# Wider instructions in the LRU window of a two-layer hybrid trunk, filler tiles moved ahead of its convolutions, and VectorE's copies between its units

**Profile.** How to read it: one execution, slowest core, us unless ns; L and a number is a source line. 1 busy time by engine, 2 the same in 40 slices (tenths; PEclk the granted TensorE clock), 3 DMA queues, 4 the chain that set the end, 5 groups by cost and what they waited for, 6 DMA issues and landing times.

```text
span 2393.7 us, 49865 instructions; the slowest of 8 cores (2376.2 to 2393.7 us)
## 1 busy us (share of the span) xinstructions
PE 2149.3 (90%) x20202; PEld 1019.5 (43%) x20456; DVE 1115.0 (47%) x1485; ACT 958.3 (40%) x1415; POOL 233.2 (10%) x327
## 2 busy tenths in 40 slices
PE   1787988899999899999999878799999999999997
PEld 0333434444444444444443333344444444444444
DVE  2359982127655422322151999411656563232315
ACT  2678862233333422222155989223233252222211
POOL 2011210000001011111001012000000101111000
PEclk9999999999999999999999999999999999999998
DMA  9646561242463565446346034222334422322222
GB/s 204 89 54 87 76 93 20 37 62 34 61 153 46 71 72 72 73 75 89 49 128 84 8 51 61 37 37 42 48 54 124 76 49 39 53 37 33 37 31 106
DMA packets 163983, 158.57 MB, mean 66 GB/s; under 512 B 27952, under 2 KB 146096, under 8 KB 163760
## 3 DMA queue, kind: packets, MB, share of 16 engines
q0 software_dynamic: 146480, 123.05, 37.6%
q1 hardware_dynamic: 17280, 32.31, 4.3%
HBM read 265.79 MB, written 12.62 MB: 116 GB/s over the span
## 4 chain that ended last, share of the span: by engine, by line
PE 79%; DVE 7%; issue 7%; ACT 4%; DMA 2%; DVEq 0%; POOL 0%; ACTq 0%; POOLq 0%
PE ps L497 45%; PE ps L781 9%; PE ps L636 9%; PE ps L510 8%; PE ps L682 3%; DMA ws<-w_mod 2%; PE ps L541 1%; PE ps L601 1%; PE ps L600 1%; DVE X L1270 1%; DVE X L1296 1%; DVE AM L1251 1%; PE ps L557 1%; PE ps L478 1%; DVE X L1319 1%
## 5 line engine op out<-in xcount | busy, mean ns | idle before, releaser
L497 PE MATMUL ps<-hT,ws 128*128 128x512 bf16 x4997 | 1158.6, 382 | 63.8 <-issue 18.2
L497 PEld LDWEIGHTS ps<-hT,ws 128*128 128x128 bf16 x5184 | 498.6, 98 | 661.5 <-issue 93.9
L1019 ACT ACTIVATE AM<-ps,dpl 128x512 f32<-128x512 f32 x192 | 131.8, 687 | 402.9 <-PE ps L497 399.0
L636 PE MATMUL ps<-AM,ws 128*128 128x512 bf16 x950 | 239.9, 382 | 6.7 <-DVE AM L1341 6.2
L781 PE MATMUL ps<-AM,ws 128*128 128x512 bf16 (+1 forms) x1116 | 232.8, 367 | 9.9 <-issue 4.4
L1437 DVE SCALAR_TENSOR_TENSOR AM<-ps,ppt,AM 128x512 bf16<-128x512 f32 x132 | 93.0, 746 | 279.8 <-ACT AM L1092 279.8
L1092 ACT ACTIVATE AM<-ps,ppt 128x512 f32<-128x512 f32 x132 | 83.6, 684 | 328.1 <-PE ps L510 328.1
L1428 DVE CAST AM<-ps 128x512 bf16<-128x512 f32 x132 | 90.8, 689 | 167.4 <-PE ps L497 167.4
L781 PEld LDWEIGHTS ps<-AM,ws 128*128 128x128 bf16 x1144 | 112.4, 99 | 126.5 <-issue 13.2
L510 PE MATMUL ps<-AM,dg 32*32 32x512 bf16 x7680 | 139.0, 380 | 11.9 <-issue 10.5
L636 PEld LDWEIGHTS ps<-AM,ws 128*128 128x128 bf16 x960 | 94.4, 98 | 121.1 <-issue 9.3
(11 more groups left out here) (135 smaller groups left out, 2054.3 us busy)
## 6 DMA issues: line engine op xcount, KB each, us to landing
ws<-w_in POOLq DMA_DIRECT2D x32, 1024.0 KB, 11.6
ws<-w_mod POOLq DMA_DIRECT2D x24, 1024.0 KB, 11.9
ws<-ffn_up POOLq DMA_DIRECT2D x22, 1024.0 KB, 9.9
X<-xS SPq DMA_DIRECT2D x4, 2048.0 KB, 18.3
ws<-ffn_down POOLq DMA_DIRECT2D x8, 1024.0 KB, 10.2
xkeep<-X SPq DMA_DIRECT2D x3, 2048.0 KB, 7.3
X<-xkeep SPq DMA_DIRECT2D x3, 2048.0 KB, 16.9
X<-xP SPq DMA_DIRECT2D x2, 2048.0 KB, 15.0
```

Of the source, the lines that this page charges most:

```text
L497: i = h.matmul(out, lhsT=ws[:, k, jj * 128:(jj + 1) * 128], rhs=hT[:, k, cols(b)], start=k == 0, stop=k == 7)
L636: i = h.matmul(ps[:, i_, :], lhsT=lhs, rhs=rhs, start=k == 0, stop=k == nk - 1)
L1019: h.activation(out=tgs[s], in_=ps[:, bankF("g", l, br, m, b), :], func=AF.Tanh, bias=dcol(l, "hbg", br * 8 + m, 1), scale=0.5).then_inc(*M ...
```

**Starting point.**

- time, median of 3 runs: 2439.98 us (2387.69 to 2465.28)
- the profiled execution's own time, and its span: 2395.36 us, 2393.7 us
- spans of the 8 cores in it: 2376.2 to 2393.7 us
- TensorE matmul busy: 2149.3 us (90%)
- VectorE, ScalarE busy: 1115.0 us (47%), 958.3 us (40%)
- chain that ended last: PE 79%, DVE 7%, issue 7%, ACT 4%, DMA 2%

**Computes.**

```
# two layers; the same weights for context (x_prompt) and latents (x_sample)
h = rmsnorm(x, p["norm1_g"]) * (1 + sc1) + sh1
z = h @ p["w_in"]
zx, zg, zf, zc, zs, zgate = split(z)
xc = dwconv1d(zx, p["lru_conv_w"], p["lru_conv_b"], LRU_PAD)       # A: bidirectional RG-LRU, 8 blocks of 128
for each direction:
    r = sigmoid(block_diag(xc, wa, ba)); i = sigmoid(block_diag(xc, wx, bx))
    log_a = -8 * r * softplus(-lam); a = exp(log_a)
    u = sqrt(-expm1(2 * log_a)) * (i * xc)
    h_t = a_t * h_(t-1) + u_t                                      # scan over time
y_a = (gelu(zg) * (h_f + h_b)) @ p["lru_out"]
y_b = fft2(zf).real @ p["fourier_out"]                             # B: channels and time
za, zb = split(zc)                                                 # C: conformer convolution, 31 taps
y_c = silu(layernorm(dwconv1d(za * sigmoid(zb), ...))) @ p["conf_out"]
y_d = (bs * dwconv1d(cs * xs, ...)) @ p["sc_out"]                  # D: short gated convolution
merged = sum(sigmoid(zgate + b_gate) * [y_a, y_b, y_c, y_d])
x = x + g1 * (merged @ p["w_o"])
# then a gated FFN with a 3x3 (latents) or 1x3 (context) depthwise convolution between up and down
```

**Modification.** The three block convolutions go in the order 0, 1, 2, so that their banks lie side by side, and ScalarE writes xb and x32 with one instruction of 1536 columns each instead of two each. For the context unit, ScalarE's square and square root and VectorE's gated input and its product take both directions in one instruction of 1024 columns instead of two of 512. In column 2 of the table, fillers come before the next chunk's convolution in TensorE's order instead of after it, and the table now has a tile there or ahead of it in more of the steps. VectorE does the fillers of columns 0 and 1 (the copies of st1) ahead of the context's gated input and no longer at the end of the step. The first three gate tiles of `branch_out` (g.00 to g.02) move into step 7, three za tiles move from step 7 into the tail, and the load of the gate's weights is queued ahead of that of lru_out.

```diff
@@ -203,15 +203,15 @@
...
 WINDOW = """
-0: zf.00 | zf.01 | mod.4 | st1.00 zf.02 st1.01 | st1.02 zf.10
-1: zf.11 | zf.12 | mod.5 | st2p.0 st1.10 zf.20 st1.11 | st1.12 zf.21
-2: zf.22 | st2p.1 st1.20 | mod.6 | zf.30 st1.21 zf.31 | st1.22 zf.32
-3: st2p.2 | st2.00 | mod.7 | st1.30 st1.31 | st1.32 st2.10
+0: zf.00 | zf.01 | zf.02 mod.4 | st1.00 zf.10 st1.01 | st1.02 zf.11
+1: st2p.0 | st1.10 zf.12 | zf.20 mod.5 | st1.11 zf.21 | st1.12 zf.22
+2: st2p.1 | st1.20 | zf.30 mod.6 | st1.21 zf.31 | st1.22 zf.32
+3: st2p.2 st1.30 | st1.31 | st1.32 mod.7 | st2.00 | st2.10
 4: st2p.3 | st2.20 | | st2.30 | st2.01
 5: | st2.11 | mod.8 | st2.21 | st2.31
 6: zb.00 | zb.01 zb.02 | mod.9 mod.10 | zb.10 zb.11 | zb.12 zb.20
-7: zb.21 | zb.22 zb.30 | mod.11 | zb.31 zb.32 za.00 za.01 | za.02 za.10
-tail: za.11 za.12 za.20 za.21 za.22 za.30 za.31 za.32
+7: zb.21 | zb.22 zb.30 | mod.11 | zb.31 zb.32 g.00 g.01 | g.02 za.00
+tail: za.01 za.02 za.10 za.11 za.12 za.20 za.21 za.22 za.30 za.31 za.32
 """
...
-        sP = [amf(45056 + 2048 * i, 512) for i in range(2)]
+        aPP = [amf(36864 + 4096 * i, 1024) for i in range(2)]
+        sPP = amf(45056, 1024)
...
+        iPP = [X[:, 8192 + 1024 * i:9216 + 1024 * i] for i in range(2)]
...
             for hh_ in range(2):
+                q_std((l_, "in", 10 + hh_), w_in[l_], (10 + hh_) * 512)
                 q_std((l_, "lruout", hh_), lru_out[l_], hh_ * 512)
-                q_std((l_, "in", 10 + hh_), w_in[l_], (10 + hh_) * 512)
...
-                for b in (1, 2, 0):
+                for b in BLOCKS:
                     w.wait_ge(("lru_pad", l, c, b if b == 0 else 2))
                     i_ = take_l("xc", l, c, b)
...
-                DG.free(("xc_ps", l, c, 0), "lru", l, c)
+                DG.free(("xc_ps", l, c, 2), "lru", l, c)
...
-                        w.wait_ge(("xb", l, c, min(b, 1)))
+                        w.wait_ge(("xb", l, c))
...
+            def gate_tile(l, br, m, b):
+                ws = weights(l, "in", 10 + 2 * br + m // 4)
+                proj(ps[:, take_f("g", l, br, m, b), :], ws, m % 4, l, 1, b).then_inc(*M.up("gate_ps", l, br, m, b))
...
-                    ws = weights(l, "in", 10 + 2 * br + hh)
...
                         for b in BLOCKS:
-                            proj(ps[:, take_f("g", l, br, m, b), :], ws, mq, l, 1, b
-                                 ).then_inc(*M.up("gate_ps", l, br, m, b))
+                            if br or m:
+                                gate_tile(l, br, m, b)
                             i_ = 4 + PF4.take("y", l, br, m, b) if br == 0 else PL4.take("y", l, br, m, b)
...
                 i.then_inc(*M.up("stat_ps", l, b))
+                if b == 2:
+                    for n in range(2):
+                        PL4.take("msq", l, 3 + n)
...
@@ -831,12 +841,11 @@
                 for c in range(8):
                     for s, u in enumerate(UNITS):
                         lru_unit(l, c, u)
-                        if s < 2:
-                            for f in SHARES[l][c, s]:
-                                filler(l, f)
+                        for f in SHARES[l][c, s]:
+                            filler(l, f)
                     if c < 7:
                         lru_conv(l, c + 1)
-                    for s in (2, 3, 4):
+                    for s in (3, 4):
                         for f in SHARES[l][c, s]:
                             filler(l, f)
                     if c < 6:
...
-                i_ = bankL("xc", l, c, 1)
+                i_ = bankL("xc", l, c, 0)
+                xc = ps[:, i_:i_ + 3, :].rearrange("p a t -> p (a t)")
                 if c:
...
                 w.wait_ge(("xc_ps", l, c, 2))
-                h.activation(out=xb[:, 512:1536], in_=ps[:, i_:i_ + 2, :].rearrange("p a t -> p (a t)"), func=AF.Identity,
-                             bias=bias).then_inc(*M.up("xb", l, c, 1))
+                h.activation(out=xb, in_=xc, func=AF.Identity, bias=bias).then_inc(*M.up("xb", l, c))
                 if c:
-                    w.wait_ge(("ix", l, c - 1, "P", 1))
-                h.activation(out=x32[:, 512:1536], in_=ps[:, i_:i_ + 2, :].rearrange("p a t -> p (a t)"),
-                             func=AF.Identity, bias=bias).then_inc(*M.up("x32", l, c, 1))
-                w.wait_ge(("xc_ps", l, c, 0))
-                h.activation(out=xb[:, 0:512], in_=ps[:, bankL("xc", l, c, 0), :], func=AF.Identity,
-                             bias=bias).then_inc(*M.up("xb", l, c, 0))
-                h.activation(out=x32[:, 0:512], in_=ps[:, bankL("xc", l, c, 0), :], func=AF.Identity,
-                             bias=bias).then_inc(*M.up("x32", l, c, 0))
+                    w.wait_ge(("ix", l, c - 1, "P"))
+                h.activation(out=x32, in_=xc, func=AF.Identity, bias=bias).then_inc(*M.up("x32", l, c))
                 for b in range(4):
-                    PL4.free(("x32", l, c, 1 if b in (1, 2) else 0), "xc", l, c, b)
+                    PL4.free(("x32", l, c), "xc", l, c, b)
                 h.activation(out=small[:, 48:49], in_=consts[:, 0:1], func=AF.Tanh)
...
             def lru_roots(l, c):
-                for d in range(2):
-                    if c:
-                        w.wait_ge(("uin", l, c - 1, "P", d))
-                    w.wait_ge(("a", l, c, "P", d))
-                    h.activation(out=sP[d], in_=aP[2 * (c % 2) + d], func=AF.Square).then_inc(*M.up("a2", l, c, "P", d))
-                for u, d, s in (("F", 0, sS[0]), ("B", 1, sS[1]), ("P", 0, sP[0]), ("P", 1, sP[1])):
-                    w.wait_ge(("a2", l, c, u, d) if u == "P" else ("a2s", l, c, u, d))
-                    h.activation(out=s, in_=s, func=AF.Sqrt, bias=cq, scale=-0.25).then_inc(*M.up("s", l, c, u, d))
+                if c:
+                    w.wait_ge(("uin", l, c - 1, "P"))
+                w.wait_ge(("a", l, c, "P", 1))
+                h.activation(out=sPP, in_=aPP[c % 2], func=AF.Square).then_inc(*M.up("a2", l, c, "P"))
+                for u, d, s in (("F", 0, sS[0]), ("B", 1, sS[1]), ("P", 0, sPP)):
+                    w.wait_ge(("a2", l, c, u) if u == "P" else ("a2s", l, c, u, d))
+                    h.activation(out=s, in_=s, func=AF.Sqrt, bias=cq, scale=-0.25).then_inc(*M.up("s", l, c, u))
...
+                elif name == "g":
+                    gates(l, 0, g, (b,))
...
-                            filler(l, f)
+                            if s < 2 or f[0] != "st2":
+                                filler(l, f)
                     lru_roots(l, c)
-                    for f in SHARES[l][c, 3]:
+                    for f in [f for f in SHARES[l][c, 2] if f[0] == "st2"] + SHARES[l][c, 3]:
                         filler(l, f)
...
-                        gates(l, 0, m, (b,))
+                        if m:
+                            gates(l, 0, m, (b,))
...
             def gate_in(l, c, u):
 
-                for d in ((0, 1) if u == "P" else (int(u == "B"),)):
-                    i = (iP if u == "P" else iS)[2 * (c % 2) + d]
-                    w.wait_ge(("i", l, c, u, d))
-                    w.wait_ge(("x32", l, c, 0 if u == "P" else 1))
-                    h.scalar_tensor_tensor(out=i, in0=i, scalar=1.0, in1=x32[:, 0:512] if u == "P" else x32[:, 512:1536],
-                                           op0=ALU.add, op1=ALU.mult).then_inc(*M.up("ix", l, c, u, d))
-                    if u != "P":
-                        a = aS[2 * (c % 2) + d]
-                        w.wait_ge(("a", l, c, u, d))
-                        h.tensor_tensor(out=sS[d], in0=a, in1=a, op=ALU.mult).then_inc(*M.up("a2s", l, c, u, d))
+                if u == "P":
+                    i = iPP[c % 2].rearrange("p (d t) -> p d t", d=2)
+                    w.wait_ge(("i", l, c, u, 1))
+                    w.wait_ge(("x32", l, c))
+                    h.scalar_tensor_tensor(out=i, in0=i, scalar=1.0,
+                                           in1=x32[:, 0:512].unsqueeze(1).to_broadcast([128, 2, 512]),
+                                           op0=ALU.add, op1=ALU.mult).then_inc(*M.up("ix", l, c, u))
+                    return
+                d = int(u == "B")
+                i, a = iS[2 * (c % 2) + d], aS[2 * (c % 2) + d]
+                w.wait_ge(("i", l, c, u, d))
+                w.wait_ge(("x32", l, c))
+                h.scalar_tensor_tensor(out=i, in0=i, scalar=1.0, in1=x32[:, 512:1536],
+                                       op0=ALU.add, op1=ALU.mult).then_inc(*M.up("ix", l, c, u))
+                w.wait_ge(("a", l, c, u, d))
+                h.tensor_tensor(out=sS[d], in0=a, in1=a, op=ALU.mult).then_inc(*M.up("a2s", l, c, u, d))
 
             def gated(l, c, u):
 
-                for d in ((0, 1) if u == "P" else (int(u == "B"),)):
-                    n = 2 * (c % 2) + d
-                    i, s = (iP[n], sP[d]) if u == "P" else (iS[n], sS[d])
-                    w.wait_ge(("ix", l, c, u, d))
-                    w.wait_ge(("s", l, c, u, d))
```

(36 more changed lines are left out.)

**Outcome.** About level: a run takes 0.27% more time than it did.

The kernel with the change takes 2396.11 us (median of 14 executions, 2390.48 at the lowest), the kernel before beside it 2390.35 us (median of 14). The ratio is 1.0027, with a 95% interval of 1.0015 to 1.0039: some 6 us slower, where 27 us faster was forecast. (In some executions of either kernel the cores of a die run at a lower clock and take some per cent longer; the ratios leave these out, and the 2439.98 us of the table before was the median of only three executions, two of which were such.) In a later measurement the ratio was 1.0006 (0.9978 to 1.0034).

The account below looks back on a forecast made before the run. The LRU windows were taken to be bound by three engines waiting for one another in turn, VectorE nearest its limit. Of 49.4 us of TensorE's waits a little over half, 27 us (1.1%), was counted: 2390 us, between 2345 and 2435.

Parts of the forecast that it names:

- A filler in front of the convolution fills most of its 21.7 us of waiting: LRU windows: TensorE's convolution waits 21.7 us for ScalarE's tanh to free its banks; a filler tile ahead fills most of that.
- The st1 tiles' 7.9 us should shrink, since VectorE's copies come earlier: LRU windows: TensorE's st1 tiles wait 7.9 us for VectorE's copies at the end of the step; these now come earlier.
- The waits for the mod addition and the za product should shrink: TensorE's waits for VectorE's mod addition (7.8 and 5.8 us) and window-end za product (6.2 us) shrink, banks being held less.
- ScalarE has slack, so its 18 us aren't counted: LRU windows: wide instructions save ScalarE about 0.29 us for each of four pairs in 16 steps, 18 us, on an engine with slack.
- VectorE is nearest to its limit: Two LRU windows, 475 us: no engine is full, VectorE works 403 us, TensorE 390, ScalarE 367; VectorE keeps its work.
- The strongest way to the other side: VectorE's copies ahead of the gated input hold up scans, 2 us in 16 steps; some 30 us slower, 2470; over 2% slower: 0.06.

**Why the prediction was wrong.**

The change made the kernel 6 us slower and not 27 us faster. The main cause: the new places of the st1 tiles in the table, for which the prediction counted a saving and no cost, cost about what the rest of the change gains. With these tiles alone put back (and the few tiles that had changed places with them), all else of the change kept, the ratio to the kernel before went from 1.0006 to 0.9966, the median core from 2374.9 to 2366.4 us, and TensorE's waits for VectorE's copies of st1 from 28.1 to 8.7 us. What is left of the change gains 11.6 us on the median core. The wider instructions alone gained 7.3 us of it; moving the gate tiles, with the za tiles and the weight loads that go with them, is worth 3 to 7 us by two pairs of runs with and without it, each pair measured at two times.

The forecast time, 2390 us, lies only 6 us from the measured 2396.11, and that is luck: 27 us off the 2440 us that the kernel before was taken to need gives 2413 us, and that kernel needed 2390.

- **"A filler in front of the convolution fills most of its 21.7 us of waiting": it did, to 6.3 us, but the time didn't follow.** This was the largest of the waits, 49.4 us together, of which the forecast took a little over half. With the widening alone the convolution waited 21.5 us and the median core was 7.3 us below before. With zf tiles in front of the convolutions and VectorE's earlier copies besides, it waited 8.2 us, and the median core was 5.0 us below before (each against the kernel before on its own chip). The time came back in other waits: TensorE's gate matmuls waited 15.6 instead of 12.1 us for ScalarE, the st1 tiles 7.8 instead of 4.5 us for it. So the largest term is worth nothing that shows. Whether it is worth something beside the moved gate tiles, no run shows.
- **"The st1 tiles' 7.9 us should shrink, since VectorE's copies come earlier": they rose to 21.6 us, and 5.0 us more in front of a mod tile.** The copies do come earlier, but the tiles came earlier still. A tile between the units needs two of four banks, and VectorE is in the midst of the recurrences then; the longest wait, 9.00 us, stands in front of a convolution, which then runs at a lower clock (4.33 instead of 2.76 us). The move of the copies only limits the damage: with it undone, the waits grew to 34.4 and 7.4 us and the median core to 16.2 us above before.
- **"The waits for the mod addition and the za product should shrink": they did, from 13.6 to 3.4 and from 6.2 to 2.9 us.** The second goes with the gate and za tiles: with those put back it was 6.8 us, and the median core was level with before instead of 3.1 us below it. How much of this is the wait and how much the order of the weight loads, which was put back too, isn't shown.
- **"ScalarE has slack, so its 18 us aren't counted": the size was twice too large, and the worth was not nothing.** The durations of single instructions do differ by 0.27 us per joined pair (0.29 forecast), but instructions that follow one another overlap, and ScalarE's busy time fell from 958 to 950 us. With the wider instructions alone, which also take 3 us from VectorE, the kernel ran at 0.9956 of before (0.9924 to 0.9989).
- **"VectorE is nearest to its limit": only in part.** Taking away 1.2 to 1.4 us of VectorE's work in each of 16 steps shortened the two windows by 5 to 6 us together, on the cores without the clock of 0.81. In step 5, with VectorE busy 23.04 of 23.74 us, the step kept its length when VectorE had 1 us less to do. A busy share of 97% over a step didn't make that engine the bound.
- **The strongest way to the other side was named as copies on VectorE that hold up the scans. What is shown is TensorE and the convolution that wait for these copies.**
- **What gives the slowest core its loss is shown only in part.** In the change's profile six cores did the first window, from the first zx matmul to the first conformer convolution, in 252.8 to 254.0 us, faster than the 254.4 to 256.9 us of before, but cores 0 and 1, at a granted clock of 0.81, took 265.7 and 269.6 us. Each of the five profiles of a kernel with early st1 tiles has two or more cores at 0.81 for some 140 to 160 us in or behind the first window; the two with the tiles put back have none, nor has that of the widening alone or the first one of the kernel before. But a second profile of the kernel before, of an execution of 2434 us, has it on four cores, on two of them in the first window. Whether the early tiles bring the lower clock about stays open.

**What to carry to other kernels.**

The waits of one engine couldn't be summed as gains here, where three engines wait for one another in turn: the convolution's filled wait came back as others, and of 19 us of waits that went with the early st1 tiles 8.5 us came off. Before a tile is moved into a gap of one engine, ask when the engine that must empty its PSUM bank will come to it in its own order; if that is after the next tile wants a bank, the tile makes a wait in the place that it was to fill. Joining two narrow instructions into a wide one can pay on an engine that looks to have slack: with ScalarE busy for 77% of the two windows, taking 8 us from it and 3 us from VectorE gave some 7 us back. And what such a joining saves is read from the engine's busy time, not from the durations of single instructions, which overlap.

**What the runs showed of the hardware.**

With the change the granted clock took a third level beside 1.0 and 0.5 of full speed (2.4 and 1.2 GHz): 0.81, on two neighbouring cores, on one of them through 85 us in which TensorE was busy for 79.68. Such a core took 12 to 16 us longer in the first window than the other six. The Trainium skill (page "TensorE: Matmul & The Clock Gate", section "Seeing it yourself") has a peak-current limit that takes a whole die to 13/16 (0.8125) of the clock. The level agrees with this trace, the extent doesn't: cores 2 and 3 of the same die were not brought to 0.81, and core 2 had 0.96 between 235 and 320 us. (With VectorE's sum of the latent directions left out, all four cores of that die had 0.81 between 238 and 321 us, and two of the other die.)

```profile
235.00:320.00 85.00, 78.62 (x437) 35.86 (x435) 77.82 (x75) 74.03 (x84) 27.72 (x37) 0.96 0.78 106
```
